# Decoder layer on 8 cores: places of samples, turned outputs, value blocks and weight loads

## The edit

The order in which the engines issue work, and in which weights are loaded, changes; the arithmetic stays.

- TensorE and ScalarE do the pooling matrices ahead of the mixers' first round. VectorE does the samples' part (`dve_samples`) behind the first scan, and ScalarE writes the samples' states one round later. The tile SPS moves to another place.
- In each round the outputs of group `it - 3` are turned back ahead of the matrices of group `it - 2`, on TensorE and on VectorE.
- The transfer that lays out the samples' inputs (`sp_uus`) is issued behind the second pooling state's load.
- Weights come in another order and start in other slots. The first may load once the mixers' outputs are done; the loads no longer wait for the end of the GLU.
- Value blocks 0 to 5 stand behind key blocks 2 to 7; block 6 stands ahead of the norm's sums and block 7 behind them. Query blocks 0 to 3 run on column block 0, then each on blocks 1 and 2 together.
- In the norms the addition follows its multiplication at a distance of two instead of one.

```diff
     def sp_u_pool(self, sp):
...
             sp.e.dma_start(out=es0[:, 0:15], in_=self.poolT[m]).then_inc(*sp.dma("es%d" % (m % 2), m))
+            if m == 1:
+                self.sp_uus(sp)
...
     def act_states(self, en, q):
         SP = self.SP[q % 2]
-        en.wait_ge("spb", 0)
-        copy(en, self.SBF[q % 3][:, :, :, 65:81], self.SPB[:, :, 4 * q:4 * q + 4, :]).then_inc(*en.sig("sbs", q))
-        if q == 1:
-            en.wait_ge("hs", 0)
         if q >= 2:
             en.wait_ge("sbf", q - 2)
+            en.wait_ge("hs", q - 2)
...
     def pe_mix(self, pe):
+        self.pe_w_pool(pe)
         for it in range(11):
             if it < 8:
                 self.pe_turn(pe, it)
                 self.pe_coef(pe, it)
-                if it == 0:
-                    self.pe_w_pool(pe)
                 self.pe_states(pe, it)
+            if it >= 3:
+                self.pe_back(pe, it - 3)
             if 2 <= it < 10:
                 self.pe_within(pe, it - 2)
                 self.pe_outputs(pe, it - 2)
-            if it >= 3:
-                self.pe_back(pe, it - 3)
...
-        self.dve_samples(dve)
         for it in range(11):
             if 1 <= it < 9:
                 self.dve_scan(dve, it - 1)
+                if it == 1:
+                    self.dve_samples(dve)
+                self.dve_samples_end(dve, it - 1)
+            if it >= 3:
+                self.dve_back(dve, it - 3)
             if 2 <= it < 10:
                 self.dve_within(dve, it - 2)
-            if it >= 3:
-                self.dve_back(dve, it - 3)
...
-    RING = ([(t, i) for i in range(8) for t in ("wo", "wk")] + [("wv", i) for i in range(4)] + [("wq", i) for i in range(4)]
-            + [("wv", 4), ("wv", 5), ("wq", 4), ("wv", 6), ("wv", 7), ("wq", 5), ("wq", 6), ("wq", 7)])
+    RING = ([(t, j) for i in range(8) for t, j in (("wo", i), ("wk", i), ("wv", i - 2)) if j >= 0] + [("wv", 6), ("wv", 7)]
+            + [("wq", i) for i in range(8)])
+    KV = [n for i in range(8) for n in (2 * i, 2 * i + 1, 12 + 2 * i, 13 + 2 * i) if i >= 2 or n < 4] + [28, 29, 30, 31]
...
-        if n >= 4:
-            free = self.used_up(*self.RING[n - 4])
-        else:
-            free = ("gl", 7) if n < 2 else ("y", (15, 1))
-        self.wload(pool, n % 4, (tag, i), src[i], KC, 256, free)
+        free = self.used_up(*self.RING[n - 4]) if n >= 4 else (("y", (15, 1)), ("y", (15, 1)), ("gl", 3), ("gl", 7))[n]
+        self.wload(pool, self.ring(tag, i), (tag, i), src[i], KC, 256, free)
...
     def pool_ring(self, pool):
-        pool.wait_ge("zte", (7, 1))
-        pool.wait_ge("bT", 23)
-        pool.e.dma_start(out=self.MT, in_=self.memT_d, max_dma_last_dim=8192).then_inc(*pool.dma("mt", 0))
...
+        for n, (t, i) in enumerate(self.RING):
+            self.pool_ring_load(pool, t, i)
+            if n == 1:
+                pool.e.dma_start(out=self.MT, in_=self.memT_d, max_dma_last_dim=8192).then_inc(*pool.dma("mt", 0))
+            if n == 3:
+                pool.wait_ge("rot", 7)
+                pool.e.dma_start(out=self.ONES, in_=self.ones_d).then_inc(*pool.dma("ones", 0))
...
     def dve_ln(self, dve, t, blocks=BLOCKS):
...
-            for kc in range(KC + 1):
+            for kc in range(KC + 2):
                 if kc < KC:
                     x = self.RT[:, kc, c0:c1]
                     tt(dve, x, x, R[:, c0:c1], ALU.mult).then_inc(*dve.sig("lnm", (t, b, kc)))
-                if kc:
-                    x = self.RT[:, kc - 1, c0:c1]
-                    dve.wait_ge("lnm", (t, b, kc - 1))
-                    tt(dve, x, x, N[:, c0:c1], ALU.add).then_inc(*dve.sig("lnn", (t, b, kc - 1)))
+                if kc >= 2:
+                    x = self.RT[:, kc - 2, c0:c1]
+                    dve.wait_ge("lnm", (t, b, kc - 2))
+                    tt(dve, x, x, N[:, c0:c1], ALU.add).then_inc(*dve.sig("lnn", (t, b, kc - 2)))
...
     def pe_to_q(self, pe):
...
         for i in range(8):
             self.pe_ring_chunks(pe, "wo", i, self.ABT, "res")
             self.pe_keys(pe, i)
-        self.pe_values(pe, 0)
+            if i >= 2:
+                self.pe_values(pe, i - 2)
+        self.pe_values(pe, 6)
         self.pe_ln(pe, "1")
-        for i in range(1, 4):
-            self.pe_values(pe, i)
+        self.pe_values(pe, 7)
         need = lambda kc, b: ("lna", ("1", kc, b))
-        for b in range(3):
-            for i in range(4):
-                self.pe_ring_chunks(pe, "wq", i, self.AT, "qT", (b,), need)
-        self.pe_values(pe, 4)
-        self.pe_values(pe, 5)
-        self.pe_ring_chunks(pe, "wq", 4, self.AT, "qT")
-        self.pe_values(pe, 6)
-        self.pe_values(pe, 7)
-        for i in range(5, 8):
+        for i in range(4):
+            self.pe_ring_chunks(pe, "wq", i, self.AT, "qT", (0,), need)
+        for i in range(4):
+            self.pe_ring_chunks(pe, "wq", i, self.AT, "qT", (1, 2), need)
+        for i in range(4, 8):
             self.pe_ring_chunks(pe, "wq", i, self.AT, "qT")
```

More of the change, by code:

```diff
@@ L296, in tensors @@
         self.SP = [self.sb("SP%d" % i, [128, 2, 4, K1], F32, o + 4608 * i) for i in range(2)]; o += 9216
-        self.SPS = self.sb("SPS", [128, 2, 32, 16], F32, o - 4608)
+        self.SPS = self.sb("SPS", [128, 2, 32, 16], F32, OFF_BT + 13088)
         self.TQ = [self.sb("TQ%d" % i, [128, 32, 16], F32, o + 2048 * i) for i in range(3)]
@@ L838, in act_states, with act_sample_states @@
             copy(en, SP[:, :, p, :], self.bank_of["p", g2][:, 0:2 * K1].rearrange("p (r k) -> p r k", r=2)).then_inc(*en.sig("sp", g2))
+    def act_sample_states(self, en, q):
+        en.wait_ge("spb", 0)
+        copy(en, self.SBF[q % 3][:, :, :, 65:81], self.SPB[:, :, 4 * q:4 * q + 4, :]).then_inc(*en.sig("sbs", q))
     def pool_zero_ut(self, pool):
@@ L908, in dve_scan @@
         ps = slice(4 * q, 4 * q + 4)
-        tt(dve, self.HS[:, :, ps], self.HS[:, :, ps], SP[:, :, :, 128:K1], ALU.add).then_inc(*dve.sig("hs", q))
         tt(dve, X, SP[:, :, :, 0:128], both(C, 128), ALU.mult)
@@ L930, in dve_scan, with dve_samples_end @@
         dve.wait_ge("sbf", q)
+    def dve_samples_end(self, dve, q):
+        H = self.HS[:, :, 4 * q:4 * q + 4]
+        tt(dve, H, H, self.SP[q % 2][:, :, :, 128:K1], ALU.add).then_inc(*dve.sig("hs", q))
     def pe_within(self, pe, q):
@@ L1035, in pe_mix @@
                 self.pe_outputs(pe, it - 2)
-            if it >= 3:
-                self.pe_back(pe, it - 3)
     def act_mix(self, en):
+        self.act_w_pool(en)
         for it in range(10):
@@ L1043, in act_mix @@
                 self.act_coef(en, it)
-                if it == 0:
-                    self.act_w_pool(en)
                 self.act_states(en, it)
+            if 1 <= it < 9:
+                self.act_sample_states(en, it - 1)
             if it >= 2:
@@ L1075, in pool_mix @@
         for b in range(4):
-            pool.e.dma_start(out=self.WG[b], in_=self.w_glu[b], max_dma_last_dim=8192).then_inc(*pool.dma("ws%d" % b, "wg"))
+            pool.e.dma_start(out=self.WG[b], in_=self.w_glu[b], max_dma_last_dim=8192).then_inc(*pool.dma("win%d" % b, "wg"))
         for q in range(1, 8):
@@ L1093, in pe_glu @@
             if mo % 2 == 0:
-                pe.wait_ge("ws%d" % (mo // 2), "wg")
+                pe.wait_ge("win%d" % (mo // 2), "wg")
                 W = self.WG[mo // 2]
@@ L1125, in sp_glu @@
         sp.e.dma_start(out=self.BG, in_=self.bglu_d).then_inc(*sp.dma("bglu", 0))
-    RING = ([(t, i) for i in range(8) for t in ("wo", "wk")] + [("wv", i) for i in range(4)] + [("wq", i) for i in range(4)]
-            + [("wv", 4), ("wv", 5), ("wq", 4), ("wv", 6), ("wv", 7), ("wq", 5), ("wq", 6), ("wq", 7)])
+    RING = ([(t, j) for i in range(8) for t, j in (("wo", i), ("wk", i), ("wv", i - 2)) if j >= 0] + [("wv", 6), ("wv", 7)]
+            + [("wq", i) for i in range(8)])
+    KV = [n for i in range(8) for n in (2 * i, 2 * i + 1, 12 + 2 * i, 13 + 2 * i) if i >= 2 or n < 4] + [28, 29, 30, 31]
     def ring(self, tag, i):
-        return self.RING.index((tag, i)) % 4
+        return (self.RING.index((tag, i)) + 2) % 4
     def used_up(self, tag, i):
@@ L1141, in pool_ring_load @@
         n = self.RING.index((tag, i))
-        if n >= 4:
-            free = self.used_up(*self.RING[n - 4])
-        else:
-            free = ("gl", 7) if n < 2 else ("y", (15, 1))
-        self.wload(pool, n % 4, (tag, i), src[i], KC, 256, free)
-    def pool_ring(self, pool):
-        pool.wait_ge("zte", (7, 1))
-        pool.wait_ge("bT", 23)
-        pool.e.dma_start(out=self.MT, in_=self.memT_d, max_dma_last_dim=8192).then_inc(*pool.dma("mt", 0))
-        for i in range(8):
-            self.pool_ring_load(pool, "wo", i)
-            self.pool_ring_load(pool, "wk", i)
-        for i in range(4):
[L1156 to L1163, removed]
-        for i in range(5, 8):
-            self.pool_ring_load(pool, "wq", i)
```

(34 more changed lines are left out.)

## The program it belongs to

```python
u = x @ w_in
a_out, new_pool = pool_mixer(u[..., :D_POOL], pool_buf, pos0, w_pool, pool_scale)
b_out, new_re, new_im = ssm_mixer(u[..., D_POOL:], h0_re, h0_im, ...)   # state scan, gelu, half-GLU
mix = jnp.concatenate([a_out, b_out], axis=-1) @ w_out
h = layer_norm(ALPHA * x + mix, ln1_g, ln1_b)
h = layer_norm(ALPHA * h + cross_attn(h, mk, mv, w_q, w_o), ln2_g, ln2_b)   # mk, mv = mem @ w_k, mem @ w_v
f, new_conv = conv_ffn(h, conv_buf, w_gate, w_up, conv_w, conv_b, w_down)
y = layer_norm(ALPHA * h + f, ln3_g, ln3_b)
```

## The kernel as it stood

| | |
|---|---|
| median of 3 runs | 2335.1 us (2330.97 to 2335.29) |
| profiled execution, its own time | 2327.49 us |
| span of its slowest core (core 5) | 2325.9 us |
| spans of the 8 cores | 2300.1 to 2325.9 us |
| busy: TensorE, VectorE, ScalarE, GpSimd | 1903.7, 1072.5, 650.5, 225.4 us |
| share of the chain that ended last: TensorE, DMA, VectorE | 69%, 12%, 11% |
| granted TensorE clock, mean of core 5 | 0.897 |

### Profiler output for the unedited kernel

The page is one execution under the profiler, slowest core; times in us unless marked ns, Lnnn a source line. Parts: engine busy times, 40 slices in busy tenths (PEclk is TensorE's granted clock), DMA queues, the critical chain, the costliest instruction groups (busy, mean ns, idle before and its releaser), DMA issues.

```text
span 2325.9 us, 34976 instructions; the slowest of 8 cores (2300.1 to 2325.9 us)
## 1 busy us (share of the span) xinstructions
PE 1903.7 (82%) x12972; PEld 972.6 (42%) x12972; DVE 1072.5 (46%) x2180; ACT 650.5 (28%) x1347; POOL 225.4 (10%) x287
## 2 busy tenths in 40 slices
PE   5988445669979797669927999999999999998960
PEld 2444223335544444344413444444444444444430
DVE  8927687614473014343583333333333333332675
ACT  2111433321135254331147223113112203202113
POOL 2000565000000111110000000000000000000000
PEclk9999666679989897779968999999999999999985
DMA  9362200087681969997202444154243354253403
GB/s 167 53 102 54 37 1 1 31 209 140 123 150 23 152 108 171 167 169 126 55 1 37 74 73 75 32 98 72 49 84 72 56 91 74 48 99 59 74 10 154
DMA packets 68054, 196.08 MB, mean 84 GB/s; under 512 B 16544, under 2 KB 23712, under 8 KB 67248
## 3 DMA queue, kind: packets, MB, share of 16 engines
q0 software_dynamic: 44912, 165.70, 41.7%
q1 hardware_dynamic: 22976, 28.14, 3.9%
HBM read 343.84 MB, written 15.47 MB: 154 GB/s over the span
## 4 chain that ended last, share of the span: by engine, by line
PE 69%; DMA 12%; DVE 11%; issue 3%; ACT 2%; SPq 1%; POOL 1%; DVEq 0%; ACTq 0%; POOLq 0%
PE psb L1589 28%; PE psb L1175 16%; PE psb L1609 14%; DMA ws<-kTs 6%; PE psb L435 4%; DVE RT L111 2%; DVE RW L111 2%; DMA WIN<-w_in_s 2%; DMA ws<-w_o 2%; DVE RW L917 1%; PE psb L1099 1%; PE psb L1195 1%; ACT RT L125 1%; DMA ws<-w_q 1%; SPq L476 1%
## 5 line engine op out<-in xcount | busy, mean ns | idle before, releaser
L1589 PE MATMUL psb<-AT,ws 128*128 128x512 bf16 (+1 forms) x4224 | 661.4, 318 | 54.0 <-ACT AT L125 51.2
L1589 PEld LDWEIGHTS psb<-AT,ws 128*128 128x128 bf16 x4224 | 320.8, 98 | 393.8 <-issue 57.1
L1609 PE MATMUL psb<-ACTG,ws 128*128 128x512 bf16 (+1 forms) x2112 | 332.5, 318 | 10.9 <-DMA ws<-w_down 8.5
L1609 PEld LDWEIGHTS psb<-ACTG,ws 128*128 128x128 bf16 x2112 | 159.9, 98 | 182.8 <-issue 16.4
L130 ACT ACTIVATE GE<-psb 128x512 f32<-128x512 f32 x88 | 47.7, 594 | 485.9 <-PE psb L1589 485.9
L121 DVE SCALAR_TENSOR_TENSOR RT<-RT,psb 128x512 f32<-128x512 f32 x144 | 68.1, 528 | 210.4 <-PE psb L1175 173.1
L111 DVE TENSOR_TENSOR RT<-RT,psb 128x512 f32<-128x512 f32 (+1 forms) x192 | 90.7, 528 | 150.0 <-PE psb L1609 150.0
L121 DVE SCALAR_TENSOR_TENSOR CA<-GE,CW,CA 128x975 f32<-128x975 f32 (+3 forms) x176 | 125.9, 757 | 55.9 <-ACT CA L125 51.0
L1512 DVE TENSOR_REDUCE SM<-psb 4x1 f32<-4x256 f32 (+2 forms) x100 | 41.5, 416 | 237.5 <-PE psb L1471 236.4
L131 DVE COPY GS<-psb 128x64 f32<-128x64 f32 x44 | 9.9, 224 | 294.7 <-ACT GE L125 294.7
L1175 PE MATMUL psb<-AT,ws 128*128 128x512 bf16 (+1 forms) x768 | 127.1, 324 | 17.8 <-ACT AT L125 11.6
(11 more groups left out here) (230 smaller groups left out, 2398.8 us busy)
## 6 DMA issues: line engine op xcount, KB each, us to landing
ws<-w_gate POOLq DMA_DIRECT2D x22, 1024.0 KB, 8.1
ws<-w_up POOLq DMA_DIRECT2D x22, 1024.0 KB, 8.0
ws<-kTs POOLq DMA_DIRECT2D x16, 1024.0 KB, 34.5
ws<-vs POOLq DMA_DIRECT2D x16, 1024.0 KB, 40.1
ws<-w_down POOLq DMA_DIRECT2D x32, 512.0 KB, 5.7
RT<-xr SPq DMA_DIRECT2D x4, 2180.0 KB, 20.4
yT<-RT SPq DMA_DIRECT2D x4, 2176.0 KB, 8.1
ws<-w_out POOLq DMA_DIRECT2D x8, 1024.0 KB, 9.6
```

Source lines behind the costliest of these rows:

```text
L1589: ins = pe.e.matmul(banks[b][:, 0:c1 - c0], W[:, kc, mm * 128:(mm + 1) * 128], self.AT[:, kc, c0:c1], start=(kc == 0), stop=(kc == KC - 1))
L1609: ins = pe.e.matmul(banks[b][:, 0:c1 - c0], W[:, fl, (mo % 2) * 128:(mo % 2 + 1) * 128], A[:, fl % 8, c0:c1], start=(fl == 0), stop=(fl == ...
```

## A guess before measuring

The prediction took the mixers as bound by a chain through VectorE, the stage behind by TensorE and its weight waits. Terms -22 -5 -2 -18 -14 +7 -2 sum to -56: 2335.1 becomes 2279 us, between 2262 and 2300.

## On the chip

Change in run time: -2.3%.

The changed kernel takes 2279.85 us (median of 4 runs, 2278.73 to 2395.99) where the kernel before takes 2333.13 us (4 runs, 2330.97 to 2335.29). The ratio is 0.977, with a 95% interval of 0.9751 to 0.9789: 2.3% faster, 53 us by the medians. In some runs here, 2395.99 us among them, the cores of one die ran at a lower clock; the ratios and the times of the experiments leave such runs out.

What follows compares the result with a forecast made beforehand.

Steps and rivals of the forecast that it cites:

- Turned-back outputs: Mixers' rounds: VectorE's 3.48 us idle per round goes as outputs are ready during the scan; about 7 rounds, -22 us.
- Head of the mixers: Start of mixers: first scan begins near 252 instead of waiting for pooling matrices, -5; small transfers in pooling move apart, -2.
- w_out under the GLU: GLU to residual products: the 21.1 us wait for w_out goes, save some 3 us for the last GLU product, -18.
- Weights and values: Queries: waits for w_v and w_q go, -14; value blocks no longer fill TensorE's time during the first norm, +7.
- The +7: First norm: TensorE's first query chunk waits as much for the cast and is paced 7 us more by the norm's operations.
- Norm's spacing: Norms: spacing addition from multiplication removes no wait that a row shows, 0 us.
- A steadier clock: Later stages: they move unchanged, and a steadier clock gives perhaps -2 us.
- The strongest way to the other side: Residual products: three loads per round queue, six rounds grow 13 us each, 78 us, giving 2357 us; chance of slower 0.04.

## Review

### Why the total was right, and which steps behind it were not

The change makes the kernel 2.3% faster, 2333.13 to 2279.85 us, and the forecast was 2279. The gain is waiting time taken away ahead of attention: the mean span of the cores fell by 46.4 us, of which 50.3 us fell ahead of attention and 3.7 us were added from there on. The main cause is not one thing but four, each sized by undoing it alone in the changed kernel. Weight order with value blocks and query loop: 13.1 us in its stages. The head of the mixers: 9.9 us (4.0 in the pooling, 5.9 in the mixers). Outputs turned back ahead of the matrices: 8.8 us. Loads under the GLU: 7.5 us in the GLU's stage. These make 39.3 us. Another 6.9 us stand in the GLU's stage between the kernel before and the one with its loads late but in the new order. They are put down to w_out being issued ahead of the memory tile: it then landed in 9.4 us instead of 15.3 (mean of the cores), but that order was not run alone. Together 46.2 of 50.3. The other 4.1 us, 3.0 of them in the mixers, were not traced to a part.

Point by point:

- **Turned-back outputs: forecast -22 us, measured -8.8.** TensorE turns a group's outputs back ahead of the next matrices, so that they are ready while VectorE scans. The mechanism was right: VectorE's 3.48 us of idle time in a round vanished and came back when the order was undone. The step that failed is its size, 3.2 us in each of 7 rounds, in two ways. First, only six groups are turned back under a scan. The last two have none, and VectorE's waits for them grew, to 4.71 and 4.96 us on core 5. Over all groups the waits fell from 24.1 to 9.9 us (mean of the cores), 14.2 us and not 22. Second, VectorE's operations grew longer, as its work now runs closer beside GpSimd's: between the two orders of turning, its idle time in the stage fell by 13.7 us and its busy time rose by 5.0 us. The same eight scans take 2.65 us when GpSimd is done and 5.06 to 5.90 us beside it. With most of GpSimd's rotations taken out the mixers' stretch fell by 16.6 us, all of it VectorE's busy time, and the kernel to 0.9689 of before, so this contention is on the path. The forecast took VectorE's durations from the old rounds as fixed.
- **Head of the mixers: forecast -5 in the mixers and -2 in the pooling, measured -5.9 and -4.0.** These are what came back when the samples' part, the pooling matrices and the samples' transfers were put back as before. Mechanism right: VectorE's first scan follows GpSimd's first rotation, after 11.9 us of waiting where it waited 17.2 us for the matrices. The pooling part was sized too low: VectorE's wait for the pooling states, 13.6 us, fell to 3.9 us, and the layout's transfers, 22.81 us of their queue when issued first, took 8.75 us when issued later. Most of that is hidden, since TensorE's products set the pace of that stage behind its first tiles.
- **w_out under the GLU: forecast -18, measured -14.4.** The wait of 21.1 us went as said. What was missing is that the loads now share the DMA engines with the residual input (DMA share 1.01 from 440 to 480 us on core 5), and that the GLU's bias lands late: ScalarE waits 12.0 us for it on one of the slower cores, and the GLU's products last 34.4 us instead of 31.8 (mean of the cores). Loading the bias first shortened that stage from 37.1 to 34.8 us and lengthened the next from 173.3 to 176.5, with the kernel at 0.9783 of before against 0.977. So the late bias does cost that stage its 2.3 us, but moving it wins nothing: w_out's second tile then comes late.
- **Weights and values: forecast -14, and +7 for the norm, measured -13.1 in all.** The waits for w_v and w_q (12.2 and 3.2 us) went. The +7 is the step that missed. The norm's first cast came 26.4 us after its first sum before and 14.1 us after it now (core 5). Before, ScalarE was held up ahead of the cast by the stores of three value blocks: it waited about 3.5 us for a free staging tile four times. With only the weight order, value blocks and query loop put back the cast came 23.8 to 27.1 us after the sum again. With those blocks ahead of the norm the cast starts earlier, which paid for most of TensorE's lost filler work: TensorE waits 12.0 us for the cast, as before (11.6), and, ahead of it, 3.3 us for ScalarE, which is itself held up by a staging tile.
- **Norm's spacing: forecast 0, and no gain shows.** It was not undone alone. 0.604 us for an operation against 0.603, and the stretch with the second and third norm moved by 1.1 us, the other way.
- **A steadier clock: forecast -2, at most 1.4 seen.** No row gave its size. With the 21.1 us wait gone, TensorE's granted clock on core 5 is 1.00 from 500 to 520 us, where it was 0.56. With the early loads and the old weight order, the same residual work took 152.2 us instead of 153.6; that those 1.4 us are the clock's was not shown. Behind attention nothing was gained.
- **The strongest way to the other side** was a weight stream that three loads in a round would choke. It came near: the DMA share rose from 0.71 to 0.98. TensorE was still busy for all of 60 us there, and the stage took 173.3 us where 153.6 and six value blocks of 3.49 us make 174.5. The estimated share was 0.9.

That the sum met the time is luck in good part. In the means of the cores the gain is 46.4 us and not 56. By stages, the mixers gave 9.3 us less than forecast (17.7 for 27), the GLU 3.6 less, and 3.7 us were added from attention on, where 2 were to be gained. The pooling gave 3.1 us more and the stretches from w_out to attention 6.1 more. The slowest core of the traced executions gained 48.7 us, 2325.9 to 2277.2, a little more than the mean. The rest, up to the 53 us of the medians, is that the traced execution of before, 2327.49 us, was itself faster than the median of its kernel.

On the contention, the Trainium skill, "SBUF — State Buffer", section "Who interferes with whom", says that a VectorE instruction with two inputs in SBUF contends with a GpSimd instruction that reads SBUF. The traces agree: two additions with both inputs in SBUF took 1.29 us alone, 2.84 us in a round beside GpSimd, and 9.39 us beside an unbroken run of its operations, at 250.59 us on core 1 of the kernel after.

### What to carry to other kernels

When a change lets an engine start earlier, look up what will then run beside it, and take its durations from rows in which that neighbour works and from rows in which it does not: here the same eight scans took 2.65 or 5.90 us. When a wait is to be hidden under other work, count the rounds that have that work: here the last two had none, and their waits grew. A transfer pulled under another stage competes with that stage's small ones; with the DMA share near 1, here their order moved the wait and did not remove it. A weight ring is worth laying out so that a slot's last use lies a whole round ahead of its next tile's first use, and filler work placed inside a latency should not need a resource, here the staging tiles, that holds up the engine which ends that latency.

### What the runs showed of the hardware that was not expected

- A transfer of small pieces holds its issuing queue for very different times: the same four took 22.81 us and 21.20 us when issued first and 8.75 us when issued some 16 us later.
- A bias of 4 KB landed in 1.5 to 3.3 us with the weight loads behind it and in 7.2 to 10.5 us with them ahead of it, over the 8 cores; the 1 MB tile of w_out took 40 us in the crowded stretch.
- Cores of one kernel differ by more than the change's parts: spans of 2255.0 to 2277.2 us. The difference begins ahead of the pooling's end (226.3 to 235.9 us), so a part of a few microseconds is read from stretches, as a mean over cores.
